# Attention by pairs of heads with turned scores in F32R, head norm and modulation pairs beside it

## The chip, the cores and the metric

The kernel runs as one program on one core of a Trainium2 chip. Its time is the device time of an execution in microseconds (us); lower is better. TensorE is called PE here, its loads of the stationary operand PEld, VectorE is DVE, ScalarE is ACT, GpSimd is POOL and the engine that issues most of the DMAs is SP. SBUF is the working memory, PSUM the eight banks into which PE writes.

## The reference, cut to what matters

Two layers over 512 latent tokens and 256 context tokens of width 1024. The first (even) layer has a bidirectional chunked gated DeltaNet with four heads beside an attention with eight query heads, two key and value heads and a head size of 64; the concatenated outputs go through one output projection. The second layer has a short gated convolution. Each layer ends with a gated MLP. Every block's input is modulated by vectors that come from the conditioning vector `c` through `mod_w`, a matrix of 1024 by 6144 for each layer. The change concerns these parts:

```python
def gqa_softmax(q, k, v):            # q 512 x 8 heads x 64; k, v: 768 x 2 heads x 64
    s = einsum('bqkgd,bskd->bkgqs', q, k) * HD ** -0.5
    p = softmax(s, axis=-1)
    return einsum('bkgqs,bskd->bqkgd', p, v)

def dn_output(o, gate, w_norm):      # after the DeltaNet, head by head
    return rms_norm(o, w_norm) * silu(gate)

y = concatenate([dn_output(...), gqa_softmax(...)]) @ w_out
mod = split(silu(c) @ mod_w[layer] + mod_b[layer], 6)
```

The gains of the query and key norms are drawn around 8, so that scores are large and the exponentials need their row maxima subtracted.

## The kernel before, in words

Activations lie turned: channels on the 128 partitions, tokens along the free dimension. Every weight matrix is loaded in units of 256 columns. ACT copies a unit to a high part in F32R, the matmul's single-pass 32-bit format, DVE subtracts to make the low part, and PE multiplies in three F32R terms: high by high, high by low, low by high (`mm3`, lines 556 to 562, for the projections and the MLPs). Each engine has one program written out by hand; semaphores order them, and an engine that waits holds up everything behind it in its program. The weights come through a ring of slots, `w_raw`, `w_hi` and `w_lo`, two each.

The order of the even layer is: input projection; DeltaNet (twelve chunk and direction steps in six rounds, up to line 950); a short stage that turns the values and norms and gates the DeltaNet's heads; attention; output projection (`out_units`, from line 1088). Four engines work through these together.

The stage between DeltaNet and attention: PE turns the values (line 957); ACT squares the four heads (line 1433), PE sums the squares over partitions (line 963), ACT takes the root, DVE the reciprocal (line 2026), PE spreads the result over the rows (line 969), DVE multiplies by norm and gate (lines 2032 and 2035), ACT and DVE split the result into high and low parts for the output projection (lines 1441 and 2038). PE runs matmuls without a result (`warm`, line 952) while it waits.

Attention goes in 32 steps, head by head and within a head by blocks of 128 queries. In a step PE multiplies the queries by all 768 keys in plain F32 (lines 1007 and 1008; an F32 matmul is two instructions in the trace), queries on the partitions. DVE takes the row maximum from PSUM (line 2065); ACT takes the exponential with the negative maximum as bias and the row sum as its accumulator (line 1465); DVE multiplies by the reciprocal of the sum (line 2047). PE turns the block's probabilities in six transposes (line 980); ACT and DVE copy them out of PSUM as high and low parts (`PTh`, line 1451, and `PTl`, line 2053). When a head's four blocks are there, PE multiplies the values by them in F32R over the following steps (lines 991 to 993, 18 matmuls of 512 columns to a head). Step i's scores go into one of two pairs of PSUM banks, so that two steps are under way.

Between the steps eleven column pairs of `mod_w` (256 columns each, called mod pairs) are multiplied by `c` and summed: SP loads a pair into a free ring slot, ACT multiplies eight blocks of 128 by 256 by their part of `c` (`products`, line 1309), POOL adds them in three instructions (`mod_parts`, line 2283), and PE sums over partitions (`mod_columns`, line 579). The step of each is set by `mod_block` (line 217). The column sums of all early pairs and of these lie in PSUM bank 7.

After the last step PE runs the last head's values, and then the first unit of the output projection, whose weights ACT and DVE split in attention's steps 16 and 33. `norm_weights` (line 1985) turns the sums into the norm weights that the output projection's evictions need.

Of the kernel before, what the change touches and what calls it, by code (L numbers as in the profile page):

```python
# [12 lines left out]
P = 128  # L13
# [40 lines left out]
def hybrid_trunk(nc, A, out):  # L54
    ctx = ExitStack()
    with ctx:
# [116 lines left out]
        PTh = [view(region(f"PTh{i}", NT * SEQ, a0, F32R), "p (n t) -> p n t", t=SEQ) for i, a0 in enumerate((88, 57))]  # L173
        PTl = [view(region(f"PTl{i}", NT * SEQ, a0, F32R), "p (n t) -> p n t", t=SEQ) for i, a0 in enumerate((100, 69))]
        prob = [region(f"prob{i}", ALL, a0) for i, a0 in enumerate((81, 84, 54))]
        stat = region("att_stat", 4 * 32, 112)
        Vh = view(region("Vh", NT * P, 114, F32R), "p (n t) -> p n t", t=P)
        Vl = view(region("Vl", NT * P, 117, F32R), "p (n t) -> p n t", t=P)
# [38 lines left out]
        def mod_block(i, lag):  # L217

            return [j for j in range(ATT0, LATE) if 5 * (j - ATT0) // 2 + 2 + lag == i]

        def slot_of(j):

            if j < LATE:
                return (3, 5, 1)[(j - ATT0) % 3]
            return 1 + (j - LATE) % 2 if j < SC0 else 1 + (j - SC0) % 4
# [17 lines left out]
        def column_bank(j):  # L243

            return 7 if j < LATE else 1
# [135 lines left out]
        def rope_tile(e):  # L381
            return aq[:, e, :] if e < 4 else ak[:, CTX:ALL]

# [8 lines left out]
        def _(sp):  # L392
# [25 lines left out]
            def load_mod_pair(j):  # L418
# [11 lines left out]
                if j == LATE:  # L430
                    sp.wait_ge(sem("pv"), A_HEADS)
# [58 lines left out]
            sp.wait_ge(sem("mod_done"), 2 * LATE)  # L490
# [60 lines left out]
        def _(pe):  # L551
# [25 lines left out]
            def mod_column(b, m, acc):  # L577

                mm(bank(b, 1, 16 + m), acc, ones[:, 0:1], start=True, stop=True).then_inc(sem("mod_done"), 1)

            def mod_columns(pairs):
                for j in pairs:
                    if j < LATE:
                        pe.wait_ge(sem("mod_acc"), acc_c(j))
                    else:
                        pe.wait_ge(sem("late"), late_sums(j))
                    acc = macc[:, j % 6, :] if j < EARLY else slot_tile(j)[:, 0, :] if j < LATE else sums_tile(j)
                    for part in range(2):
                        mod_column(column_bank(j), 16 + 2 * j + part, acc[:, part * P:(part + 1) * P])
# [314 lines left out]

            pe.wait_ge(sem("dn_ready"), 1)
# [15 lines left out]
            for s in range(NT):  # L921
# [4 lines left out]
                if more:  # L926
                    for d in range(2):
                        turned_product(k + 2 + d, 0)
                for d in range(2):
                    new_values(k + d)  # L930
                scores(k + 1)
                if more:
                    for d in range(2):
                        halves(k + 2 + d)
                outputs(k)
                state(k)
                if more:
                    for d in range(2):
                        turned_product(k + 2 + d, 1)
                outputs(k + 1)  # L940
# [1500 lines left out]
```

## Time and profile before

Three timed executions gave 1671.56, 1676.91 and 1680.54 us.

| | us |
|---|---|
| median of the timed executions | 1676.91 |
| span of the profiled execution, first to last instruction | 1674.9 |
| median less span | 2.0 |
| end of the DeltaNet's last result (DVE line 1891, start 484.11, 0.70 long) | 484.8 |
| first score matmul of attention (PE line 1007) | 501.96 |
| first matmul of the output projection (PE line 1104) | 644.66 |

The page lists one execution. A busy share is the time in which an engine had an instruction running; a matmul's record holds its way through the array too, so that the distance between two starts, and not the length of one, tells how fast matmuls follow each other. The granted clock of PE is given as a share of full speed: 1.0 is 2.4 GHz and 0.5 is 1.2 GHz. The chain of waits is followed back from the last instruction, at each step to what released it. A group of instructions is listed with its line, engine, output and inputs, shape, count, busy time and mean, and then with the engine's idle time ahead of it and what ended that.

### The profile page before, as it was taken

What the parts mean: (1) busy time and instruction counts of PE and PEld (TensorE: products, weight loads), DVE (VectorE), ACT (ScalarE), POOL (GpSimd) and SP (SyncE); (2) the same over time, 40 slices, a digit from 0 to 9 for tenths busy, and PEclk for the clock granted to TensorE, in tenths of its full rate; (3) what the DMA queues carried; (4) which work ended last, traced back from release to release, by engine and by line L of the source; (5) the groups of instructions that cost most, each with busy time, mean ns of one, the idle gap of its engine ahead of it and who ended that gap; (6) DMA issues with size and microseconds to landing.
All of it is one profiled execution on the core that took longest, in us unless ns stands there. A gap on an engine that the chain in (4) does not pass through costs nothing.

```text
span 1674.9 us, 19524 instructions
## 1 busy us (share of the span) xinstructions
PE 1569.7 (94%) x7778; PEld 1278.5 (76%) x7778; DVE 892.0 (53%) x1203; ACT 668.5 (40%) x1044; POOL 291.1 (17%) x206
## 2 busy tenths in 40 slices
PE   8899896689998899999999999999999999999997
PEld 2688786578975567788888888778887788888886
DVE  2645523876557775765554434475676644444222
ACT  2443536301227673354433322255532443443221
POOL 3028602334623342200000002000012000000000
PEclk9899899679999899999999999999998999999999
DMA  9325600000021215224422222346522222332221
GB/s 345 102 88 176 176 23 16 1 1 1 1 76 58 94 51 151 76 76 151 144 85 97 95 92 91 101 151 201 176 76 74 78 91 87 98 100 94 92 91 51
DMA packets 153909, 160.20 MB, mean 96 GB/s; under 512 B 11383, under 2 KB 151144, under 8 KB 152808
## 3 DMA queue, kind: packets, MB, share of 16 engines
q1 hardware_dynamic: 153344, 158.95, 29.7%
q8 instruction: 53, 0.87, 0.2%
q10 hardware_dynamic: 488, 0.18, 0.0%
q14 instruction: 24, 0.20, 0.0%
HBM read 157.03 MB, written 2.10 MB: 95 GB/s over the span
## 4 chain that ended last, share of the span: by engine, by line
PE 79%; DVE 11%; ACT 4%; POOL 3%; issue 2%; DMA 0%; SPq 0%; DVEq 0%; ACTq 0%; POOLq 0%
PE ps L559 18%; PE ps L560 18%; PE ps L561 18%; POOL mod_raw_e L2283 2%; DVE sub_prod L1826 1%; DVE blocks_inv L1829 1%; PE ps L1026 1%; PE ps L617 1%; PE ps L952 1%; PE ps L980 1%; PE ps L1007 1%; PE ps L1027 1%; PE ps L1028 1%; DVE w_lo L1617 1%; PE ps L675 1%
## 5 line engine op out<-in xcount | busy, mean ns | idle before, releaser
L1617 DVE TENSOR_TENSOR w_lo<-w_raw,w_hi 128x2048 fp32r<-128x2048 f32 x100 | 233.7, 2337 | 456.7 <-ACT w_hi L1255 456.7
L559 PE MATMUL ps<-h_hi,w_hi 128*128 128x512 f32 x968 | 380.3, 393 | 2.2 <-DVE w_lo L1617 2.2
L560 PE MATMUL ps<-h_lo,w_hi 128*128 128x512 f32 x968 | 379.0, 392 | 0.0
L561 PE MATMUL ps<-h_hi,w_lo 128*128 128x512 f32 x968 | 378.8, 391 | 0.0
L1255 ACT ACTIVATE w_hi<-w_raw 128x2048 fp32r<-128x2048 f32 x100 | 191.3, 1913 | 260.0 <-PE ps L561 225.2
L559 PEld LDWEIGHTS ps<-h_hi,w_hi 128*128 128x128 f32 x968 | 183.3, 189 | 40.7 <-DVE w_lo L1617 2.7
L561 PEld LDWEIGHTS ps<-h_hi,w_lo 128*128 128x128 f32 x968 | 183.1, 189 | 38.6
L560 PEld LDWEIGHTS ps<-h_lo,w_hi 128*128 128x128 f32 x968 | 183.4, 189 | 37.7
L559 PE MATMUL ps<-mid_hi,w_hi 128*128 128x512 f32 x338 | 133.8, 396 | 0.0
L561 PE MATMUL ps<-mid_hi,w_lo 128*128 128x512 f32 x338 | 132.4, 392 | 0.0
L560 PE MATMUL ps<-mid_lo,w_hi 128*128 128x512 f32 x338 | 132.2, 391 | 0.0
L2395 POOL TENSOR_TENSOR sum_acc_y<-sum_acc_y,sum_y 128x512 f32<-128x512 f32 x18 | 25.3, 1407 | 591.7 <-ACT sum_y L1491 591.7
L561 PEld LDWEIGHTS ps<-mid_hi,w_lo 128*128 128x128 f32 x338 | 63.9, 189 | 13.7
L2395 POOL TENSOR_TENSOR tmp<-tmp,tmp 128x512 f32<-128x512 f32 x6 | 7.8, 1293 | 380.6 <-ACT tmp L1487 380.6
L560 PEld LDWEIGHTS ps<-mid_lo,w_hi 128*128 128x128 f32 x338 | 63.9, 189 | 13.0
L559 PEld LDWEIGHTS ps<-mid_hi,w_hi 128*128 128x128 f32 x338 | 63.8, 189 | 12.8
L2283 POOL TENSOR_TENSOR mod_raw_e<-mod_raw_e 128x1024 f32<-128x1024 f32 (+1 forms) x24 | 57.3, 2387 | 85.7 <-ACT mod_raw_e L1309 84.7
L2283 POOL TENSOR_TENSOR mod_raw_c<-mod_raw_c 128x1024 f32<-128x1024 f32 (+2 forms) x33 | 49.6, 1502 | 94.6 <-ACT mod_raw_c L1309 92.8
L2085 DVE TENSOR_SCALAR y<-ps,post_w 128x512 f32<-128x512 f32 x32 | 24.0, 749 | 72.4 <-ACT tmp L1487 30.3
L1539 ACT ACTIVATE mid_hi<-tmp 128x512 f32 (+1 forms) x44 | 27.1, 633 | 66.4 <-DVE tmp L2189 66.4
L1532 ACT ACTIVATE tmp<-tmp 128x512 f32<-128x512 f32 x44 | 27.8, 633 | 62.8 <-DVE tmp L2171 62.2
L1274 ACT ACTIVATE h_hi<-tmp,modv 128x512 fp32r<-128x512 f32 x32 | 23.1, 724 | 64.9 <-DVE tmp L2144 57.0
(360 smaller groups left out, 2751.7 us busy)
## 6 DMA issues: line engine op xcount, KB each, us to landing
w_raw<-in_ffn_w_up SPq DMA_DIRECT2D x44, 1024.0 KB, 5.1
w_raw<-in_ffn_w_down SPq DMA_DIRECT2D x16, 896.0 KB, 4.7
mod_raw_e<-in_mod_w SPq DMA_DIRECT2D x12, 1024.0 KB, 5.3
w_raw<-in_sc_w_in SPq DMA_DIRECT2D x12, 1024.0 KB, 5.2
mod_raw_c<-in_mod_w SPq DMA_DIRECT2D x11, 1024.0 KB, 5.2
mod_raw_s<-in_mod_w SPq DMA_DIRECT2D x11, 1024.0 KB, 7.8
w_raw<-in_hyb_w_in SPq DMA_DIRECT2D x9, 1024.0 KB, 7.8
mod_raw_a<-in_mod_w SPq DMA_DIRECT2D x8, 1024.0 KB, 16.0
```

Of the source, the lines that this page charges most:

```text
L559: mm(dst, hi, xh[:, k0 + k, :], start=first and k == 0, stop=False)
L560: mm(dst, hi, xl[:, k0 + k, :], start=False, stop=False)
L561: i = mm(dst, lo, xh[:, k0 + k, :], start=False, stop=last and k == nk - 1)
L617: i = mm(bank(n)[0:2], cvec[:, k, :], mraw_a[k][:, n * SEQ:(n + 1) * SEQ], start=k == 0, stop=k == KC - 1)
L1255: nc.scalar.activation(whi[s][:, :], raw[s][:, :], ACT.Copy).then_inc(sem("w_hi"), 1)
L1274: nc.scalar.activation(out_[:, c, :], (ctmp if hb == 0 else tmp)[c % 2][:, 0:n], ACT.Identity, bias=shift(c)).then_inc(sem("h_hi"), 1)
L1532: nc.scalar.activation(tmp[2 * par + r][:, :], tmp[2 * par + r][:, :], ACT.Silu).then_inc(sem("sg"), 1)
L1539: nc.scalar.activation(mid_hi[:, bass.ds(2 * i + (2 * j0 + r), 1), :].rearrange("p c t -> p (c t)"), tmp[2 * par + r][:, :], ACT.Copy).the ...
L1617: V.tensor_tensor(wlo[s][:, :], raw[s][:, :], f32(whi[s][:, :]), ALU.subtract).then_inc(sem("w_lo"), 1)
L2085: V.tensor_scalar(y[:, t, :], b, pw, None, ALU.mult).then_inc(sem("yev"), 1)
L2283: G.tensor_tensor(dst, a, b, ALU.add).then_inc(sem("mod_acc"), 1)
L2395: G.tensor_tensor(a[:, :], a[:, :], q[t % 2][:, :], ALU.add).then_inc(sem("ya"), 1)
```

## The change

Scores are turned: keys stand on the partitions and queries along the free dimension, so that the exponentials come out in the layout which the values' matmul needs and the transposes go. Heads h and h+4 lie in the two halves of the 128 partitions and are taken as a pair. There are four pairs and six blocks of 128 keys, 24 items; PE multiplies each half of the partitions for itself, into a bank of its own, in three F32R terms.

As the maximum of a query now lies across partitions, the scores are also computed the other way round, for the maxima alone (`row_fill`: 8 for a pair, each with 6 matmuls of 64 rows and 384 columns; DVE reduces two banks, `row_max`). POOL builds the negative maxima as a diagonal (`peak_diag`), and a matmul of ones by that diagonal subtracts them from the turned scores within PSUM. Half of the partitions of the values' stationary operand hold ones, so that the values' matmul yields the row sums too; the division comes at the end of a pair (`sums_turned`, `inverse_sums`, `inverse_rows`, `heads_normed`). ACT takes each exponential twice, once into F32R and once into F32, and POOL subtracts the two to make the low part.

The mod pairs' products move from ACT to DVE, in place, as a chain of multiply and multiply-add, and the three POOL additions go. The head norm moves into the 24 items, and the `warm` matmuls of this stage go. POOL and ACT split queries and keys into high and low parts in the DeltaNet's last rounds; the values' transposes and the first four row fills lie in its last round, between that round's own steps.

```diff
+            def row_fill(p, j, f):
+                n = 8 * p + 2 * j + f
+                if n == 0:
+                    pe.wait_ge(sem("XF"), 2 * NT)
+                else:
+                    pe.wait_ge(sem("mx"), maxima(n))
+                if f == 0:
+                    pe.wait_ge(sem("qk"), p + 2)
...
+                for i, (q, k) in enumerate(((aq_hi, ak_hi), (aq_lo, ak_hi), (aq_hi, ak_lo))):
+                    for half, r in enumerate(HALF):
+                        m = mm(bank(2 + half, 384), q[r, p, qs], k[r, ks], start=i == 0, stop=i == 2)
+                m.then_inc(sem("sc"), 1)
+            def scores_turned(g):
+                p, n = divmod(g, NT)
+                b = 4 * (g % 2)
...
+                if g >= 2:
+                    pe.wait_ge(sem("pexp"), 2 * (g - 1))
+                if n == 0:
+                    pe.wait_ge(sem("dg"), p + 1)
+                ks = slice(n * P, (n + 1) * P)
+                for i, (k, q) in enumerate(((ak_hi, aq_hi), (ak_hi, aq_lo), (ak_lo, aq_hi))):
+                    for half, r in enumerate(HALF):
+                        mm(bank(b + half), k[r, ks], q[r, p, :], start=i == 0, stop=False)
+                for half in range(2):
+                    m = mm(bank(b + half), one_r[:, :], diag[p % 2][:, half * SEQ:(half + 1) * SEQ], start=False, stop=True)
+                m.then_inc(sem("st"), 1)
+            def values(g):
+                p, n = divmod(g, NT)
+                pe.wait_ge(sem("PT"), g + 1)
...
+                for half in range(2):
...
+                    b, cols = bank(6 + half), slice(half * SEQ, (half + 1) * SEQ)
+                    mm(b, Vh[half][:, n, :], PTh[g % 4][:, cols], start=n == 0, stop=False)
+                    mm(b, Vh[half][:, n, :], PTl[g % 4][:, cols], start=False, stop=False)
+                    mm(b, Vl[half][:, n, :], PTh[g % 4][:, cols], start=False, stop=n == NT - 1).then_inc(sem("pv"), 1)
```

PE's loop, with `MOD_SLOTS = (2, 4, 5, 8, 10, 11, 14, 16, 17, 19, 21)` and `mod_block(g, lag)` the pair whose slot plus lag is g:

```diff
+            for g in range(NITEM + VALUE_LAG):
+                p, n = divmod(g, NT)
+                fills = p + 1 < NPAIR and n < 4
+                if g < NITEM:
+                    scores_turned(g)
+                columns = mod_block(g, 1)
+                if columns or 12 <= g < 16:
+                    pe.wait_ge(sem("mx"), maxima(fills_before(g)))
+                if 12 <= g < 16:
+                    head_sums(g - 12)
+                if columns and g >= 16:
+                    pe.wait_ge(sem("osd"), 1)
+                mod_columns(columns)
+                if fills:
+                    row_fill(p + 1, n, 0)
+                if g >= VALUE_LAG:
+                    values(g - VALUE_LAG)
+                if fills:
+                    row_fill(p + 1, n, 1)
+                if p in (1, 2, 3) and n == 4:
+                    sums_turned(p - 1)
+                if p in (1, 2, 3) and n == 5:
+                    inverse_rows(p - 1)
+                if 18 <= g < 22:
+                    head_rows(g - 18)
```

ACT, DVE and POOL:

```diff
+            def exponentials(g):
+                act.wait_ge(sem("st"), g + 1)
...
+                nc.scalar.activation(PTh[g % 4][:, :], b, ACT.Exp, scale=HD ** -0.5).then_inc(sem("pexp"), 1)
+                if g >= 2:
+                    act.wait_ge(sem("PT"), g - 1)
+                nc.scalar.activation(prob[g % 2][:, :], b, ACT.Exp, scale=HD ** -0.5).then_inc(sem("pexp"), 1)
+            def mod_mac(j):
+                t, c0 = mraw_c[slot_of(j)], 9 * (j - ATT0)
+                dve.wait_ge(sem(f"mod_in{slot_of(j)}"), landed(j))
+                for k in range(KC):
+                    c = cvec[:, k, 0:1]
+                    if k < 2:
+                        i = V.tensor_scalar(t[:, k, :], t[:, k, :], c, None, ALU.mult)
+                    else:
+                        dve.wait_ge(sem("mod_mac"), c0 + k - 1)
+                        i = V.scalar_tensor_tensor(out=t[:, k % 2, :], in0=t[:, k, :], scalar=c, in1=t[:, k % 2, :],
+                                                   op0=ALU.mult, op1=ALU.add)
+                    i.then_inc(sem("mod_mac"), 1)
+                dve.wait_ge(sem("mod_mac"), c0 + KC)
+                V.tensor_tensor(t[:, 0, :], t[:, 0, :], t[:, 1, :], ALU.add).then_inc(sem("mod_mac"), 1)
+            for g in range(NITEM):
+                p, n = divmod(g, NT)
+                fills = p + 1 < NPAIR and n < 4
+                if fills:
+                    row_max(p + 1, n, 0)
+                if g in (12, 18):
+                    heads_lo(p - 2)
+                for j in mod_block(g, 0):
+                    mod_mac(j)
+                if fills:
+                    row_max(p + 1, n, 1)
+                    if n == 3:
+                        row_peak(p + 1)
+                if p and n == 4:
+                    inverse_sums(p - 1)
...
+                if p and n == 5:
+                    heads_normed(p - 1)
+                if 18 <= g < 22:
+                    gated(g - 18)
+                if 20 <= g:
+                    gated_lo(g - 20)
+            split_lo(U_WOUT, 0)
+            for g in range(NITEM):
+                if g % NT == 5 and g < NITEM - 1:
+                    peak_diag(g // NT + 1)
+                pool.wait_ge(sem("pexp"), 2 * (g + 1))
+                G.tensor_tensor(PTl[g % 4][:, :], prob[g % 2][:, :], f32(PTh[g % 4][:, :]), ALU.subtract).then_inc(sem("PT"), 1)
```

The output projection's first unit now takes the channels in the order in which the heads come (`MIX_DONE`), with the last pair's division between its channels; its weights are split only after the gated heads are done, as the slot of its high part holds the DeltaNet's output until then. SP loads the second unit once nine of the eleven pairs are summed. The later stages keep their work.

## Rows read from the trace of the kernel before

**Rows 1.** The page: the chain that ended last, by engine, share of the span.

```profile
PE 79%; DVE 11%; ACT 4%; POOL 3%; issue 2%; DMA 0%; SPq 0%; DVEq 0%; ACTq 0%; POOLq 0%
```

**Rows 2.** Busy time by stretch (start to end, length, then each engine).

```profile
485.00:502.00 17.00, 16.02 (x81) 10.74 (x81) 6.80 (x11) 6.23 (x11) 0.00 (x0) 0.90 0.39 124
502.00:645.00 143.00, 125.62 (x520) 81.16 (x521) 102.75 (x173) 98.03 (x196) 49.55 (x33) 0.93 0.21 67
```

**Rows 3.** The chain in order of time, 430 to 503: start, length, what.

```profile
484.11 0.70 DVE oT L1891
...
489.25 6.10 PE ps L952 x10
...
501.96 1.12 PE ps L1007 x2
```

**Rows 4.** Groups of instructions, 502 to 645, by line and shape: PE.

```profile
L1007 PE MATMUL ps<-ak,aq 64*128 64x512 f32 x64 | 36.7, 654 | 0.5 <-DVE oT L2035 0.5
L980 PE MATMUL ps<-const,prob 128*128 128x128 f32 x192 | 29.2, 292 | 14.4 <-DVE PTl L2053 13.7 <-DVE att_stat L2045 0.7
```

**Rows 5.** The same groups: DVE, ACT and POOL.

```profile
L2065 DVE TENSOR_REDUCE att_stat<-ps 128x1 f32<-128x768 f32 x32 | 30.5, 953 | 17.4 <-PE ps L1008 17.3
L2053 DVE TENSOR_TENSOR PTl<-ps,PTh 128x768 fp32r<-128x768 f32 x32 | 30.5, 952 | 13.8 <-ACT PTh L1451 13.8
L1465 ACT ACTIVATE prob<-ps,att_stat 128x768 f32<-128x768 f32 x32 | 28.6, 894 | 5.4 <-DVE att_stat L2067 5.3
L2283 POOL TENSOR_TENSOR mod_raw_c<-mod_raw_c 128x1024 f32<-128x1024 f32 x11 | 26.0, 2360 | 92.8 <-ACT mod_raw_c L1309 92.8
L1617 DVE TENSOR_TENSOR w_lo<-w_raw,w_hi 128x2048 fp32r<-128x2048 f32 x2 | 4.6, 2292 | 2.6 <-ACT w_hi L1255 2.6
L1255 ACT ACTIVATE w_hi<-w_raw 128x2048 fp32r<-128x2048 f32 x2 | 3.8, 1912 | 0.0
```

**Rows 6.** PE in order of time: start, length, instruction; half clock, then full.

```profile
641.16 0.63 PE L992 MATMUL ps<-PTl,Vh 128*128 128x512 f32 x1
641.59 0.63 PE L993 MATMUL ps<-PTh,Vl 128*128 128x512 f32 x1
...
644.66 0.39 PE L1104 MATMUL ps<-mix_hi,w_hi 128*128 128x512 f32 x1
644.88 0.39 PE L1105 MATMUL ps<-mix_lo,w_hi 128*128 128x512 f32 x1
```

**Rows 7.** PE in order of time: halves of the columns in turn, then whole width.

```profile
278.27 1.09 PE L737 MATMUL ps<-const,item_dev 128*64 128x128 f32 x16
...
495.74 1.61 PE L969 MATMUL ps<-const,head_dev 128*128 128x128 f32 x13
```

**Rows 8.** DVE in order of time, 357.9 to 360: two instructions that follow directly.

```profile
358.30 0.41 DVE L1855 TENSOR_TENSOR dn_xt<-dn_xt,ps 128x256 f32<-128x256 f32 x1
358.63 0.41 DVE L1857 TENSOR_TENSOR dn_x<-dn_x,ps 128x256 f32<-128x256 f32 x1
```

**Rows 9.** DVE, then POOL, in order of time, 340.5 to 346.2.

```profile
341.14 1.50 DVE L1826 TENSOR_TENSOR sub_prod<-blocks_inv,blocksT 128x135 f32<-128x135 f32 x1
342.67 1.50 DVE L1829 TENSOR_TENSOR blocks_inv<-blocks_inv,sub_prod 128x135 f32<-128x135 f32 x1
344.20 1.52 DVE L1826 TENSOR_TENSOR sub_prod<-blocks_inv,blocksT 128x156 f32<-128x156 f32 x1
345.75 0.32 DVE L1829 TENSOR_TENSOR blocks_inv<-blocks_inv,sub_prod 128x156 f32<-128x156 f32 x1
...
340.93 1.55 POOL L2324 TENSOR_TENSOR dn_xt<-blocksT,const 128x512 f32<-128x512 f32 x1 [8.30 <-PE ps L790]
342.44 3.10 POOL L2324 TENSOR_TENSOR dn_x<-blocks,const 128x512 f32<-128x512 f32 x2
```

**Rows 10.** Groups of instructions, 485 to 502: the gating of the heads.

```profile
L2032 DVE SCALAR_TENSOR_TENSOR oT<-oT,vec,ps 128x512 f32<-128x512 f32 x4 | 3.0, 743 | 5.0 <-PE ps L969 5.0
L2035 DVE TENSOR_TENSOR oT<-oT,gT 128x512 f32<-128x512 f32 x4 | 2.8, 692 | 0.1
```

More of the change, by code:

```diff
@@ new lines, in sums_turned, with inverse_rows @@
+            def sums_turned(p):
+                pe.wait_ge(sem("ov"), 4 * (p + 1))
+                pe.wait_ge(sem("mx"), maxima(8 * min(p + 3, NPAIR)))
+                if p == 2:
+                    pe.wait_ge(sem("on"), 7)
+                if p == 3:
+                    pe.wait_ge(sem("hn"), 12)
+                for j in range(NL):
+                    i = tr(bank(3, P, j * P), att_s[:, j * P:(j + 1) * P], ident)
+                i.then_inc(sem("hn"), 1)
+            def inverse_rows(p):
+                pe.wait_ge(sem("hn"), 4 * p + 2)
+                for j in range(NL):
+                    for half, r in enumerate(HALF):
+                        c = 2 * j + half
+                        i = mm(bank(3, P, j * P)[r], isum[:, c:c + 1].to_broadcast([P, HD]), ident, start=True, stop=True)
+                i.then_inc(sem("hn"), 1)
@@ new lines, in head_sums, with head_rows @@
+            def head_sums(h):
+                pe.wait_ge(sem("osq"), 2 * h + 1)
+                for j in range(NL):
+                    i = mm(bank(2, 1, 448 + NL * h + j), osq[:, j * P:(j + 1) * P], ones[:, 0:1], start=True, stop=True)
+                i.then_inc(sem("osq"), 1)
+            def head_rows(h):
+                if h == 0:
+                    pe.wait_ge(sem("osd"), 2)
+                    pe.wait_ge(sem("hn"), 8)
+                else:
+                    pe.wait_ge(sem("on"), 2 * h - 1)
+                for j in range(NL):
+                    i = mm(bank(3, P, j * P), odev[:, NL * h + j:NL * h + j + 1].to_broadcast([P, P]), ident,
+                           start=True, stop=True)
+                i.then_inc(sem("osd"), 1)
@@ L997, in _ @@
[L997 to L1015 removed]
+            for j in range(2, NL):
+                for f in range(2):
+                    row_fill(0, j, f)
@@ new lines, in _ @@
+                if s == 4:
+                    act.wait_ge(sem("ex"), 4 * NT)
+                    act.wait_ge(sem("inv"), 6)
+                    for i in range(3):
+                        operand_hi(i)
+                if s == 5:
+                    for i in range(3, 5):
+                        operand_hi(i)
+            act.wait_ge(sem("V"), 1)
+            act.wait_ge(sem("rp"), 2 * NT)
+            for half, r in enumerate(HALF):
+                nc.scalar.activation(Vh[half][:, :, r], bank(0, ALL).rearrange("p (n t) -> p n t", t=P)[:, :, r],
+                                     ACT.Copy).then_inc(sem("V"), 1)
@@ L1952, in _ @@
                 V.tensor_tensor(vnb[1][:, :, :], pbank(5), per(6, CHUNK_ORDER[1][s], 1), ALU.mult).then_inc(sem("vn1"), 1)
+                if not more:
+                    row_max(0, 0, 1)
                 intra(k + 1)
@@ L1959, in _ @@
                 rope(s)
+                if not more:
+                    row_max(0, 1, 0)
                 out_part(k)
                 new_state(k)
+                if not more:
+                    row_max(0, 1, 1)
                 if s < 2:
@@ L2062, in _ @@
[L2062 to L2077 removed]
+            dve.wait_ge(sem("gate"), HEADS)
```

402 lines of the change are left out of this document (225 added, 177 removed).

## The prediction

> **What bounds the kernel now.** I read the chain of waits first. Over the whole span 79% of it is PE and 11% DVE [rows 1]: PE is the engine to free. Then I read it in order of time where the change works. The DeltaNet's last result on DVE ends at 484.8 (484.11 + 0.70), attention's first scores start at 501.96, and the first matmul of the output projection starts at 644.66 [rows 3, 6]. So the change plays in 644.7 - 484.8 = 159.9 us: 17.2 of turning, norm and gating, with PE on 6.1 us of empty matmuls in the chain, and 142.7 of attention. By the busy times of stretches, PE has 125.6 of attention's 143.0 us, DVE 102.8, ACT 98.0, POOL 49.6, at a granted clock of 0.93 [rows 2]. A step takes 143 / 32 = 4.5 us. The transposes waited 14.4 us, nearly all for DVE [rows 4]: attention is PE's, with a loop of four engines close behind.
>
> **Prices.** At full clock (2.4 GHz) F32R matmuls of 512 columns start 0.22 us apart, at half clock (1.2 GHz) 0.43 [rows 6]. The scores are F32: a block's first 512 columns held the chain 1.12 us [rows 3], and four times the F32R distance, my estimate of their time in the array, is 0.88. The other 0.24 holds the change from whole to half rows and the way through the array; I take 0.1 for each such change.
>
> Do the two halves of the rows run side by side? No row shows halves of the rows. Sixteen matmuls on halves of the columns took 1.09 us, 13 of whole width 1.61 [rows 7]: 0.07 against 0.12 each, so column halves do. I take row halves to do so too, by this nearest row; the other end is one after the other. The Trainium skill (TensorE: Matmul & The Clock Gate, section Packing small matmuls) says that matmuls in different row groups overlap; no run here shows it yet.
>
> **PE.** An item's scores: 3 x 0.22 for the two halves, 2 x 0.22 for the maxima: 1.1, with a change 1.2. Values: 6 x 0.22 = 1.3, with a change 1.4. A row fill: 3 x 0.75 x 0.22 = 0.5, with a change 0.6. Four items of a pair carry two fills, two carry none: 4 x 3.8 + 2 x 2.6 = 20.4. Columns, turned sums and inverse rows add some 1.2 (transposes are 29.2 us for 192 [rows 4], 0.15 each). A pair is 21.6 us of PE, against eight old steps, 36.
>
> **DVE.** A reduction of 384 columns lies between 256 columns at 0.41 [rows 8] and 768 at 0.953 [rows 5]: 0.55, so 1.1 after each fill. A mod pair is 9 instructions of 256 columns; two such follow each other by 0.33 [rows 8]: 3.0, with its end 3.2.
>
> **ACT and POOL.** An exponential of 1024 columns, from 0.894 for 768 [rows 5]: 1.1, so 2.2 an item, beside PE's 2.6 to 3.8. ACT loses its products, so it stays under PE. POOL's subtraction is 1024 columns with two inputs, as the group of 2.36 us [rows 5]; with the diagonal, 7 x 2.4 = 17 us a pair. Alone, all this fits under PE.
>
> **What is late next: POOL and DVE on the same memory.** From 340.9 to 345.6 three POOL instructions ran back to back, and three DVE instructions of 135 and 156 columns took 1.50, 1.50 and 1.52 us; the next of 156 columns, with POOL done, took 0.32 [rows 9]. So a DVE instruction whose inputs both lie in SBUF stood until POOL's ended, and POOL took the next turn at once. One with an input in PSUM did not suffer: `PTl` kept a mean of 952 ns over 32 [rows 5] while POOL was busy for 49.6 of the 143 us [rows 2]. The new mod pairs are of the first kind, seven of their nine instructions, and POOL now works half of the time beside them. The Trainium skill (SBUF — State Buffer, section Who interferes with whom) says the same: two SBUF inputs on DVE contend with a GpSimd that reads SBUF, and PE and ACT wait for nobody. By that rule the old products on ACT were free of this, and the new ones are not.
>
> PE waits for this in program order: the columns of a mod pair stand one item behind its slot, ahead of the fills and values, and everything on PE queues behind them. I take one POOL instruction per mod pair, 3.2 + 2.4 = 5.6 us; the ends are none (3.2) and two (8.0), as 8.0 us span two of POOL's turns.
>
> - Slot at a pair's third item: DVE does a row maximum, the mod pair, a row maximum, 1.1 + 5.6 + 1.1; PE has values, a fill and scores meanwhile, 1.4 + 0.6 + 1.2. It waits 4.6.
> - Slot at the fifth: DVE starts 1.25 after the last fill, PE has 1.2 + 1.4 + 0.5 + 1.2: waits 2.55.
> - Slot at the sixth: DVE starts when PE goes on, with 0.3 of sums first; PE has 1.4 + 0.5 + 1.2: waits 2.8.
>
> Together 10 us: a pair takes 31.6. The first pair has no values in two items and no division: 28.3. The last has no fills, and DVE sets it: two mod pairs 11.2, four heads at 0.74 + 0.69 + 0.69 for the gate and the low part [rows 10] 8.5, other heads' work 2, and two more turns of POOL 4.8: 26.5. Sum 28.3 + 31.6 + 31.6 + 26.5 = 118.0.
>
> **Before and behind.** The DeltaNet's last round gets the values' turns (6 x 0.15) and four fills with 4 x 1.1 of maxima on DVE, between steps that wait for DVE, and the first fill waits for POOL's low parts: 3 us of it on the path (ends 1 and 6). The other four fills run one after the other, 4 x 1.7 = 6.8, and the diagonal takes 2.4. First scores at 484.8 + 3 + 6.8 + 2.4 = 497.0. The 17.2 us of norm and gate are gone; they are in the last pair's DVE time. After the last scores: exponentials 2.2, then the unit's two halves, 1.91 on ACT and 2.29 on DVE [rows 5], which the items hid before and no longer can: 6.4. The last pair's division lies between channels of the first unit, 6 x 0.22 = 1.3 us of PE each: hidden, up to 3 us if not. The new wait before the second weight load is for nine pairs in place of eleven: earlier, and I take nothing for it, as the unit is still split only after the first one.
>
> **Clock.** PE fell to half speed at places in the old stage, on average to 0.93 [rows 2]. It will wait more often now; I take 0.9 over some 80 us of PE work: 8 us (ends 0 and 14).
>
> **Sum.** 497.0 + 118.0 + 6.4 + 8 = 629.4 in place of 644.7: 15.3 us less. The profiled span of 1674.9 becomes 1659.6; with the 2.0 us that the median has over the span, 1661.6, against 1676.91.
>
> **Rivals.**
>
> A, slower. POOL's subtraction meets each mod pair twice: waits per pair 7.0 + 5.0 + 5.2 = 17.2 in place of 10, so 38.8 us a pair, and with the first and last lengthened likewise (35.5 and 33.7) 146.8, 28.8 more than forecast. PE is then busy for 21.6 / 38.8 = 56%, and I take 14 us for the clock in place of 8. That gives 1696, or 1688 if the low clock falls into PE's waits. It beats the old kernel down to a pair of about 35.5 us. For it: in rows 9 POOL got every turn. Against: POOL runs dry when PE waits.
>
> B, much faster. POOL stands back while DVE's chain goes through, its instructions following each other without a gap, as POOL has several us of slack before its values are due. Waits per pair 2.8; pairs 21.1 + 24.4 + 24.4 + 21.7 = 91.6: 26.4 less, 1635. For it: the values come two items behind. Against: in rows 9 one DVE instruction was let through at a time.
>
> C, no change. The row halves run one after the other: scores + 0.66, fills + 0.5, 8 us a pair of PE time, of which the waits for mod pairs swallow 3: 5 a pair, 17 in all: 1679. Against: rows 7.
>
> **Chances and range.** Forecast 0.40 (1650 to 1676 by its own terms), A 0.26, B 0.25, C 0.09. A measurement of this kernel tells about 0.5% from no change, 8.4 us: 1668.5 to 1685.3. Below it lie B and three quarters of the forecast's case, 0.56; within it the rest of that case, most of C and a little of A, 0.20; above it 0.24. With cases of both signs the range goes from near B to near A: 1632 to 1694.
>
> **What would show it.** Right: scores of two halves starting within a few hundredths of a us; multiply-adds of the mod pairs in two kinds, under 0.5 us and above 2, the long ones ending with a POOL subtraction; PE's longest waits at the mod columns for the mod pairs, some 10 us a pair; first scores near 497 and the output projection near 629. Wrong: mod instructions all short (B); more than 35 us a pair with PE's clock under 0.85 (A); halves 0.2 us apart (C); or PE waiting most for the exponentials or the subtraction itself, which I cost at nothing because values run two items behind.

## The result, and the profile after

The changed kernel is slower: 1697.72 us median (four runs, 1687.34 to 1705.04) against 1674.24 beside it, a ratio of 1.014 with a 95% interval of 1.0109 to 1.0171. Forecast were 1661.6, so 36 us are to be explained. The profiled execution, 1705.04 us with a span of 1703.2, is the longest of the four; a second profile (1702.2 us) is read below beside it.

The first row is the page's chain by engine, the answer to [rows 1]; the others are busy times by stretch, the answer to [rows 2], with the stretch from the first scores to the first matmul of the output projection cut at the first scores of each pair of heads.

```profile
PE 78%; DVE 14%; ACT 3%; POOL 2%; issue 2%; DMA 0%; SPq 0%; DVEq 0%; ACTq 0%; POOLq 0%
485.00:502.00 17.00, 9.30 (x59) 6.42 (x59) 7.51 (x16) 0.51 (x2) 7.24 (x9) 0.75 0.40 125
502.00:664.00 162.00, 125.75 (x643) 87.44 (x641) 109.72 (x176) 65.64 (x79) 65.86 (x27) 0.84 0.20 63
499.86:538.40 38.54, 27.84 (x130) 18.07 (x130) 24.93 (x37) 11.64 (x12) 16.93 (x7) 0.77 0.12 39
538.40:579.70 41.30, 32.73 (x166) 22.14 (x165) 27.50 (x47) 14.29 (x17) 16.50 (x8) 0.80 0.23 74
579.70:620.10 40.40, 33.40 (x200) 23.93 (x198) 26.48 (x49) 18.82 (x23) 17.05 (x8) 0.92 0.25 79
620.10:663.90 43.80, 33.84 (x162) 24.59 (x160) 30.71 (x46) 20.79 (x27) 15.39 (x7) 0.84 0.18 54
```

First scores stand at 499.86 (497.0 in the second profile; forecast 497.0), the output projection starts at 663.9 where it was forecast at 629.4. Nearly the whole error lies in these 164.1 us. I split such a stretch in three: PE's waits are its length less PE's busy time; the record of the granted clock says which parts ran at 1.2 GHz, and half of PE's busy time in them is what they cost; the rest is PE's work at 2.4 GHz. Here that is 36.3 of waits, 23.5 lost at half clock, 104.3 of work.

The groups of DVE, POOL and ACT in the stage (busy us, mean ns), and what PE waited for (us in total, times, longest):

```profile
L2216 DVE SCALAR_TENSOR_TENSOR mod_raw_c<-mod_raw_c,cvec 128x256 f32<-128x256 f32 x66 | 35.5, 603 | 0.0
L2213 DVE TENSOR_SCALAR mod_raw_c<-mod_raw_c,cvec 128x256 f32<-128x256 f32 x22 | 18.9, 898 | 0.0
L2220 DVE TENSOR_TENSOR mod_raw_c<-mod_raw_c 128x256 f32<-128x256 f32 x11 | 14.8, 1347 | 0.4
L2633 POOL TENSOR_TENSOR PTl<-prob,PTh 128x1024 fp32r<-128x1024 f32 x24 | 59.9, 2494 | 93.5 <-ACT prob L1584 93.5
L1581 ACT ACTIVATE PTh<-ps 128x1024 fp32r<-128x1024 f32 x24 | 24.5, 1023 | 103.8 <-PE ps L987 103.8
```

```profile
PE ps L618 <- DVE mod_raw_c L2220: 15.1, 8, 2.5
PE ps L618 <- DVE att_top L2068: 11.8, 2, 5.9
PE ps L985 <- POOL peak_diag L2625: 3.4, 1, 3.4
PE ps L1223 <- DVE w_lo L1764: 3.2, 1, 3.2
```

PE stands at the columns of the mod pairs (L618), as forecast, never for the exponentials and only 0.5 us in all for the subtraction. The chain of waits shows one such wait in order of time (start, length, what), and POOL's record the same microseconds:

```profile
554.02 0.74 PE ps L960 x4
554.76 0.02 issue
554.78 1.02 DVE att_top L2068 x2
555.80 0.52 DVE mod_raw_c L2213 x2
556.33 4.51 DVE mod_raw_c L2216 x6
560.84 0.02 issue
560.86 2.44 DVE mod_raw_c L2220
563.31 0.94 DVE att_top L2068 x2
564.25 0.04 issue
564.29 1.01 PE ps L618 x4
```

```profile
556.08 2.49 POOL L2633 TENSOR_TENSOR PTl<-prob,PTh 128x1024 fp32r<-128x1024 f32 x1 [2.01 <-ACT prob L1584]
560.48 2.55 POOL L2633 TENSOR_TENSOR PTl<-prob,PTh 128x1024 fp32r<-128x1024 f32 x1 [1.91 <-ACT prob L1584]
```

The third of the nine mod instructions stood until POOL's first subtraction ended at 558.57 and took 2.6 us; five ran at 0.475; the last stood until POOL's second ended at 563.03 and took 2.44. Only then came the row maximum for which the next fill and the columns waited: PE stood from 558.4 to 564.3, and its columns then ran at half clock (1.01 us for four; 0.45 in the third pair, at full).

### The profile page after: what moved, and what is told of

It reads as the page before. It is cut to its first block, busy times and chain, and to the rows that moved or that the text cites. A ratio compares the mean times of both kernels' runs of the same rounds, so it can differ in the third digit from the quotient of the medians.

```text
span 1703.2 us, 19649 instructions
## 1 busy us (share of the span) xinstructions
PE 1572.3 (92%) x7896; PEld 1287.4 (76%) x7896; DVE 904.5 (53%) x1220; ACT 635.5 (37%) x926; POOL 318.1 (19%) x211
## 4 chain that ended last, share of the span: by engine, by line
PE 78%; DVE 14%; ACT 3%; POOL 2%; issue 2%; DMA 0%; SPq 0%; DVEq 0%; ACTq 0%; POOLq 0%
PE ps L598 19%; PE ps L600 19%; PE ps L599 19%; DVE mod_raw_c L2216 2%; DVE sub_prod L1979 1%; PE ps L960 1%; DVE blocks_inv L1982 1%; PE ps L1140 1%; PE ps L658 1%; PE ps L1142 1%; PE ps L1141 1%; DVE mod_raw_c L2213 1%; DVE w_lo L1764 1%; PE ps L618 1%; PE ps L1162 1%
## 5 line engine op out<-in xcount | busy, mean ns | idle before, releaser
L600 PEld LDWEIGHTS ps<-h_hi,w_lo 128*128 128x128 f32 x968 | 183.4, 189 | 38.5
L600 PE MATMUL ps<-mid_hi,w_lo 128*128 128x512 f32 x338 | 132.4, 392 | 0.0
L2633 POOL TENSOR_TENSOR PTl<-prob,PTh 128x1024 fp32r<-128x1024 f32 x24 | 59.9, 2494 | 93.5 <-ACT prob L1584 93.5
L1581 ACT ACTIVATE PTh<-ps 128x1024 fp32r<-128x1024 f32 x24 | 24.5, 1023 | 103.8 <-PE ps L987 103.8
L2293 DVE TENSOR_SCALAR y<-ps,post_w 128x512 f32<-128x512 f32 x32 | 23.9, 748 | 65.3 <-ACT sum_y L1638 31.4
L2068 DVE TENSOR_REDUCE att_top<-ps 128x1 f32<-128x384 f32 x64 | 32.7, 551 | 48.6 <-PE ps L960 48.5
```

The lines of the kernel that those rows point to most:

```text
L600: i = mm(dst, lo, xh[:, k0 + k, :], start=False, stop=last and k == nk - 1)
L1581: nc.scalar.activation(PTh[g % 4][:, :], b, ACT.Exp, scale=HD ** -0.5).then_inc(sem("pexp"), 1)
L2068: V.tensor_reduce(top[:, c:c + 1], bank(2 + half, 384), AX.X, ALU.max).then_inc(sem("mx"), 1)
L2633: G.tensor_tensor(PTl[g % 4][:, :], prob[g % 2][:, :], f32(PTh[g % 4][:, :]), ALU.subtract).then_inc(sem("PT"), 1)
```

## The experiments

All ratios are to the kernel before, run on the same chip; times of a stage are of one profiled execution.

**1. POOL's subtraction made short.**

```
-    G.tensor_tensor(PTl[g % 4][:, :], prob[g % 2][:, :], f32(PTh[g % 4][:, :]), ALU.subtract)
+    q = slice(0, 2 * SEQ if g < 4 else P)
+    G.tensor_tensor(PTl[g % 4][:, q], prob[g % 2][:, q], f32(PTh[g % 4][:, q]), ALU.subtract)
```

> From the fifth item on POOL subtracts 128 of the 1024 columns of an item; the other low parts keep old values. The changed kernel's stage, first scores to first output-projection matmul, is 164.1 us: 104.3 of PE work at full clock, 23.5 lost at half clock, 36.2 of PE waits. Theory 1 (POOL and DVE block one another): the two-input multiply-adds have no one to wait for, a mod pair falls from 6.2 to about 4.1 us, PE's waits to 16 to 20 us, and the clock's loss by some 8: 25 to 30 us less than the changed kernel, a ratio to the kernel before of 0.996 to 1.000. Rival (the wait is the mod chain's own length and its place in DVE's order): waits stay above 28 us, ratio 1.008 or more.

Ratio 1.0006 (0.9977 to 1.0034). The stage took 139.0 us: 103.7 work, 17.0 lost at half clock, 18.3 waits. From the second mod pair on all subtractions beside a mod pair are short: these ten took 4.1 us on the mean, against 6.2 for the eleven in the changed kernel; DVE's instructions and their order are the same. The one that met no POOL instruction at all took 3.44 us (at 587.71). Three took 5.1 to 5.2 because they still stood behind a diagonal, whose length the edit leaves alone.

```profile
L2216 DVE SCALAR_TENSOR_TENSOR mod_raw_c<-mod_raw_c,cvec 128x256 f32<-128x256 f32 x66 | 30.1, 522 | 0.0
L2213 DVE TENSOR_SCALAR mod_raw_c<-mod_raw_c,cvec 128x256 f32<-128x256 f32 x22 | 9.9, 491 | 0.0
L2220 DVE TENSOR_TENSOR mod_raw_c<-mod_raw_c 128x256 f32<-128x256 f32 x11 | 8.7, 791 | 0.4
```

The blocking of DVE by POOL's long subtraction is thus worth 25 us of the stage in these profiles (23 us by the medians, 1697.72 and 1674.36) and, within the intervals, the whole of the loss against the kernel before. That PE waited for the subtraction's result is no rival: 0.5 us in the changed kernel. But the blocking is not the whole reason why there was no gain: with most of it gone the change comes out even, not 15 us ahead.

**2. The mod chains left out.**

```
-                for k in range(KC):
...
                 V.tensor_tensor(t[:, 0, :], t[:, 0, :], t[:, 1, :], ALU.add).then_inc(sem("mod_mac"), 1)
```

> Of each of the eleven mod pairs on DVE only the last addition stays; the eight multiplications are left out. Theory 1: PE's waits in the stage fall from 36 to under 12 us, and if the low clock follows from the waits (theory 2) its loss falls from 23.5 to 8 or less: 35 to 42 us less than the changed kernel, ratio 0.989 to 0.993. Rival (the low clock belongs to the new form of PE's work, half rows and many short matmuls, and not to the waits): waits go, the loss at half clock stays near 20, ratio 0.998 or more. If the new row maxima and fills were what PE waits for, waits stay above 20.

Ratio 0.9908 (0.9877 to 0.9939). Stage 116.1: 105.1 work, 2.0 at half clock, 9.0 waits. In the busy-time row of its stage the number behind POOL's is PE's granted clock:

```profile
493.40:609.60 116.20, 107.17 (x649) 75.22 (x649) 54.30 (x88) 65.16 (x79) 63.39 (x27) 0.98 0.28 87
```

The same half-row fills and scores run at 0.98 when nothing makes PE stand, so the low clock is not a matter of their form. And the fills and maxima alone, with no chain between them, cost PE little in waits: 2.6 of the 9.0 us at the maxima, and 2.1 at the later diagonals, which are built from them.

**3. Empty matmuls in PE's waits.**

```
                 columns = mod_block(g, 1)
+                if columns and g + 1 < NITEM:
+                    pe.wait_ge(sem("pexp"), 2 * g)
+                    warm(4 * ((g + 1) % 2), 5 if n == 3 else 2)
```

> Ahead of the mod columns PE runs empty matmuls of 512 columns into a free score bank: five at a pair's fourth item, two at the others, in the place of its wait. Theory 2 (the clock falls because PE stands, and this is a cost of its own): the loss at half clock in the stage falls from 23.5 to about 10 us, the time by 8 to 13 us, ratio 1.006 to 1.009. Rival (the clock is not decided by these waits): loss unchanged, the empty matmuls delay PE by 0 to 8 us, ratio 1.014 to 1.019.

Ratio 1.0102 (1.0065 to 1.014), a little above the range named. Stage 157.5: 131.0 work with the empty matmuls, 11.3 at half clock, 15.1 waits. The loss at half clock halved as expected, but the empties filled 21 us of waits with 27 us of matmuls: some ran on after DVE was done. A gain in time isn't shown, as the interval overlaps that of the changed kernel (1.0109 to 1.0171). What this profile shows is that part of the clock's loss goes when PE's waits are filled.

**4. Columns an item later.**

```
-                columns = mod_block(g, 1)
+                columns = mod_block(g, 2)
```

> The columns of a mod pair stand two items behind its slot on PE in place of one; nothing else changes. Theory 1 (in DVE's order the next row maximum stands behind the mod chain, and PE's next row fill needs it): the 26.9 us of waits at the columns move to the row fills, 0 to 5 us gained, ratio to the kernel before 1.010 to 1.015. Rival (PE comes to the columns too early, a matter of one item): the waits at the columns go and none takes their place, 15 to 22 us gained with their clock, ratio 1.001 to 1.005.

Ratio 1.0116 (1.0078 to 1.0154); stage 165.8 with 39.0 of waits. The waits did not go: most of them moved to the fills (L960), behind the same row maxima:

```profile
PE ps L960 <- DVE att_top L2068: 15.8, 5, 5.9
PE ps L985 <- POOL peak_diag L2625: 6.0, 3, 3.4
PE ps L960 <- DVE att_n L2235: 5.2, 1, 5.2
PE ps L1040 <- DVE oT L2245: 4.7, 1, 4.7
```

So asking for the columns an item later doesn't help: PE then waits for the row maximum that stands behind the chain in DVE's order. An order of DVE with the maxima ahead of the chain was not run.

**5. The mod pairs as before: products on ACT, sums on POOL.**

```
+                for j in mod_block(g, 0):      # ACT, after the exponentials of item g
+                    for k in range(KC):
+                        nc.scalar.activation(t[:, k, :], t[:, k, :], ACT.Copy, scale=cvec[:, k, 0:1])
+                for j in mod_block(g, 0):      # POOL, after the subtraction of item g
+                    for n, m in enumerate((4, 2, 1)):
+                        G.tensor_tensor(t[:, 0:m, :], t[:, 0:m, :], t[:, m:2 * m, :], ALU.add)
-                for j in mod_block(g, 0):      # DVE
-                    mod_mac(j)
-                columns = mod_block(g, 1)
+                columns = mod_block(g, 3)
```

> One part of the change undone: the mod pairs are again products on ACT (eight of about 0.5 us) and three sums on POOL (2.35, 1.28 and 0.73 us), with their columns three items behind; POOL goes on subtracting from SBUF. Theory 1: DVE is free, PE's waits fall from 36 to about 15 us and the clock's loss to about 9; stage 125 to 132 us, ratio 0.990 to 0.997. Rival: POOL, with 60 us of subtractions, 48 of sums and 8 of diagonals, 116 us, now sets the pace, and an item with a mod pair holds it 6.9 us against PE's 4.4: stage 138 or more, ratio 0.999 to 1.005.

Ratio 1.0039 (1.0018 to 1.006), stage 147.1 with 26.4 of waits, 16.1 of them for the diagonals: the rival. POOL was busy for 116.2 of the 147.2 us, and the diagonal, on which the next pair's scores wait, stood behind a subtraction and three sums in its order:

```profile
523.07 4.74 POOL L2621 TENSOR_TENSOR PTl<-prob,PTh 128x1024 fp32r<-128x1024 f32 x2
527.77 4.49 POOL L2628 TENSOR_TENSOR mod_raw_c<-mod_raw_c 128x1024 f32<-128x1024 f32 x3
532.22 1.90 POOL L2613 TENSOR_TENSOR peak_diag<-const,att_peak 128x1024 fp32r<-128x1024 f32 x1
534.26 0.80 PE L985 MATMUL ps<-aq_hi,ak_hi 64*128 64x512 f32 x2 [7.09 <-POOL peak_diag L2613]
```

That I had not seen: I asked whether POOL's work fits beside PE's and not what queues in it.

**6. One pair's maxima for all.**

```
-                fills = p + 1 < NPAIR and n < 4
+                fills = False
-    pool.wait_ge(sem("mx"), 17 * (p + 1))
+    pool.wait_ge(sem("mx"), 17)
```

> The row fills and row maxima of the second to fourth pair of heads are left out; all pairs subtract the first pair's maxima, and the exponentials are scaled down by 64 so that none overflows. The mod chains stay on DVE. This takes 17.6 us from PE (24 fills of 0.735) and 26 from DVE. Theory 1 (the mod chains are the wait, whoever stands behind them): two chains of 6.2 us beside two items of 3 us still leave 7 to 9 us of waits a pair; stage 124 to 134 us, ratio 0.989 to 0.996. Rival (the new fills and maxima, in lockstep between PE and DVE, are what PE waits for): waits under 12 us, stage 105 to 112, ratio 0.977 to 0.984.

Ratio 0.9946 (0.993 to 0.9963), stage 124.5: 88.8 work, 12.5 at half clock, 23.2 waits, of which 14.8 at the columns behind the chains. The chains are a wait with or without the exact maxima. Dropping the maxima saved 15.5 us of PE's work, and of waits and clock 24 us besides: the rival may name a part of it, as a maximum behind a chain is one more thing that PE waits for; this run doesn't tell the two apart.

**7. The mod pairs moved, the subtraction out of PSUM.** The rows so far point to it: DVE was held only in instructions whose tensors all lie in SBUF, never in the row maxima out of PSUM, and in experiment 5 POOL was full as long as it subtracted.

```
-    nc.scalar.activation(prob[g % 2][:, :], b, ACT.Exp, scale=HD ** -0.5)
+    nc.scalar.activation(b, b, ACT.Exp, scale=HD ** -0.5)
+    def low_parts(g):                               # DVE, ahead of the maxima of item g + 1
+        V.tensor_tensor(PTl[g % 4][:, :], bank(4 * (g % 2), 2 * SEQ), f32(PTh[g % 4][:, :]), ALU.subtract)
-    mod_mac(j)                                      # DVE
+    G.tensor_tensor(t[:, 0:what, :], t[:, 0:what, :], bc(cvec[:, 0:what, 0], UW), ALU.mult)   # POOL, 8 or 4 blocks
+    G.tensor_tensor(t[:, 0:m, :], t[:, 0:m, :], t[:, m:2 * m, :], ALU.add)                    # m = 4, 2, 1
+    nc.scalar.activation(t[:, k, :], t[:, k, :], ACT.Copy, scale=cvec[:, k, 0:1])             # ACT, 12 of a trio's 24
```

The edit also moves the slots, takes the columns in the slot's own item, and lets the scores of an item wait for the subtraction out of their bank. The columns then stand where they stood in the changed kernel or one item beside it, so the "later on PE" of the expectation holds only for the last mod pair.

> The second exponential goes back into its PSUM bank, DVE subtracts out of PSUM (so its inputs are no longer both in SBUF), and the mod pairs are made by POOL (products and sums) with half of the products on ACT, their columns later on PE. Theory 1: DVE has 3.3 us beside PE's 4.4 us of an item with fills, PE's waits fall from 36 to about 10 us and the clock's loss to about 10: stage 125 us in place of 164, ratio to the kernel before 0.988 to 0.993. Rivals: POOL, with 22 us of work for a pair of heads, or ACT with 20, sets the pace and PE waits as much as before, ratio 1.00 to 1.01; or the score banks, now held until DVE has subtracted, hold PE for 1 us an item, ratio 1.003.

Ratio 0.9922 (0.9889 to 0.9956); stage 124.3: 104.0 work, 9.3 at half clock, 11.0 waits. The subtraction ran at 1215 ns on DVE while POOL was busy for 78 of the 124 us, with all 24 between 1194 and 1225 ns:

```profile
L2227 DVE TENSOR_TENSOR PTl<-ps,PTh 128x1024 fp32r<-128x1024 f32 x24 | 29.2, 1215 | 3.2 <-ACT ps L1593 3.2
```

Several things change at once here; what each of them is worth was not run by itself.

**8. The same, a column moved and three waits filled.** One of its columns met the wait for the norm's root (3.7 us of the 11.0 in item 17 of 24); it goes an item later. Seven empty matmuls stand ahead of the first scores.

```
-        MOD_SLOTS = (3, 4, 6, 9, 10, 12, 15, 16, 18, 20, 23)
+        MOD_SLOTS = (3, 4, 6, 9, 10, 12, 15, 17, 18, 20, 23)
+                    warm(4, 1)        # before each of four row fills
+                    warm(4, 3)        # before the first scores
```

> The version with the mod pairs on POOL and ACT and the subtraction out of PSUM, with two things more: empty matmuls in PE's waits ahead of the first scores (one ahead of each of four row fills, three ahead of the first item), and the columns of one mod pair an item later, off the wait for the norm's root that stood 3.7 us in the third pair. Theory 2 (the low clock follows a wait): the half-speed stretch of 23.9 us that began at 487.9 shrinks below 10 us and the one at 580 goes; with the wait, 6 to 10 us less than without, ratio 0.986 to 0.989. Rival (the clock is not moved by this): 0 to 4 us less, ratio 0.990 to 0.993.

Ratio 0.9842 (0.9795 to 0.9888): 1644.63 us, faster than both kernels, and more than the 6 to 10 us below experiment 7 that were expected (17 by the medians, 13 by the ratios). The busy times of its stage and PE's longest waits:

```profile
492.00:605.50 113.50, 105.36 (x649) 74.05 (x649) 72.19 (x101) 80.04 (x115) 79.53 (x45) 1.00 0.27 84
PE ps L971 <- DVE att_top L2088: 2.3, 2, 1.2
PE ps L998 <- DVE PTl L2231: 1.9, 3, 1.0
PE ps L1238 <- DVE w_lo L1784: 1.5, 1, 1.5
```

The clock is 1.00 over the whole stage, and PE has 105 of its 113.5 us.

**9. The same without the empty matmuls.**

> As the best version, but without its empty matmuls: only the one pair of columns an item later. Theory 2 (the clock falls after PE's standing ahead of the first scores, and stays low for some 24 us): half speed again from about 488 to 512, 6 us lost there; ratio 0.987 to 0.991, some 5 us more than with the empty matmuls. Rival (the low clock in the third pair's wait was what counted): no low stretch, ratio 0.983 to 0.986 as with them.

Ratio 0.9866 (0.9831 to 0.9902), stage 115.0, 2.0 at half clock. The half-speed stretch of 23.9 us of experiment 7 didn't come back in this execution; one of 10.2 us began at 493.3, mostly ahead of the first scores (499.6), where experiment 8 has none. By the ratios most of the step from 7 to 8 is the moved column, though its interval touches that of 7; whether the empties add anything stays open.

**10 and 11. Both kernels once more**, for what lies behind the stage.

> The kernel before once more, for a second profile of what lies behind the first output-projection matmul. The changed kernel has 1039.3 us there, the kernel before 1030.2 (994.8 of work at full clock, 13.6 lost at half clock, 20.9 of waits). If the 9 us belong to the change, this profile has 1029 to 1032 again; if they are the clock's variation from run to run, it has up to 1036, with 17 to 20 us lost at half clock.

> The changed kernel once more, for the same. If the 9 us belong to the change, its part behind the first output-projection matmul is again 1037 to 1041; if they are the clock's variation, 1032 to 1041 with 14 to 20 us lost at half clock. The stage itself should again be 160 to 168 us, with 33 to 39 us of waits and 18 to 26 lost at half clock.

The kernel before repeated its 1030.2 us and its 13.7 at half clock. The changed kernel had 1034.2 in place of 1039.3; in both its profiles the work is 2 us and the waits 0.5 us more than before's, and the loss at half clock 14.9 and 20.3. So 2.5 us there belong to the change (the last pair's sums and inverse rows are now in the first unit), the rest, 1 to 7 us, is the clock, whose loss there ranges from 10.2 (experiment 9) to 20.5 (experiment 2) over the profiles of the changed kernel and its variants. Its stage was 169.2 us, with 39.3 of waits and 25.9 at half clock, stage and waits a little above what was expected.

All stages side by side, us of one profiled execution (before: from 501.96 to 644.66):

```
                      stage   work   at half clock   waits   ratio
before                142.7  116.0       9.3          17.4
changed               164.1  104.3      23.5          36.3   1.014
changed, again        169.2  104.1      25.9          39.3
1 short subtraction   139.0  103.7      17.0          18.3   1.0006
2 no chains           116.1  105.1       2.0           9.0   0.9908
3 empties             157.5  131.0      11.3          15.1   1.0102
4 columns later       165.8  103.1      23.7          39.0   1.0116
5 products back       147.1  103.4      17.3          26.4   1.0039
6 one maximum         124.5   88.8      12.5          23.2   0.9946
7 moved               124.3  104.0       9.3          11.0   0.9922
9 and a column        115.0  105.1       2.0           7.9   0.9866
8 and empties         113.3  105.4       0.0           8.0   0.9842
```

## Why the prediction was wrong, step by step

The forecast's stage was 118.0 + 6.4 + 8 = 132.4 us. Taken apart in the same way it held 81.6 of PE's work (24 x 2.6 + 24 x 0.6 + 4 x 1.2), 42.8 of waits (118.0 - 81.6, and the tail's 6.4) and 8 of clock. Measured: 104.3, 36.3 and 23.5. The 31.7 us more are +22.7, -6.5 and +15.5.

**PE's work: the step that failed first.** "An item's scores ... with a change 1.2. Values ... 1.4. A row fill ... 0.6." At full clock the trace has these (start, length, what):

```profile
552.50 0.40 PE L985 MATMUL ps<-aq_hi,ak_hi 64*128 64x512 f32 x2
552.74 0.40 PE L985 MATMUL ps<-aq_lo,ak_hi 64*128 64x512 f32 x2
552.97 0.39 PE L985 MATMUL ps<-aq_hi,ak_lo 64*128 64x512 f32 x2
553.29 0.73 PE L987 MATMUL ps<-peak_diag,one_r 128*128 128x512 f32 x2
553.95 0.44 PE L960 MATMUL ps<-ak_hi,aq_hi 64*128 64x384 f32 x2
554.23 0.33 PE L960 MATMUL ps<-ak_hi,aq_lo 64*128 64x384 f32 x2
554.40 0.34 PE L960 MATMUL ps<-ak_lo,aq_hi 64*128 64x384 f32 x2
554.67 0.50 PE L1000 MATMUL ps<-PTh,Vh 128*128 128x512 f32 x1
555.00 0.39 PE L1001 MATMUL ps<-PTl,Vh 128*128 128x512 f32 x1
555.24 0.39 PE L1002 MATMUL ps<-PTh,Vl 128*128 128x512 f32 x1
...
556.90 0.40 PE L985 MATMUL ps<-aq_hi,ak_hi 64*128 64x512 f32 x2
```

From scores to scores it is 4.40 us, not 3.8: 0.79 to the maxima, 0.66 to the fill, 0.72 to the values, and 2.23 for values and second fill. The number of changes of form was right, four an item. The pitch was 0.23 and not 0.22, which makes some 0.15 of the 0.6. But a change costs 0.2 and not 0.1, as the matmul at the change and the one behind it both come 0.1 late: the maxima 0.32 behind the last scores, in a fill 0.28 and then 0.17, in the values 0.33 and then 0.24 (without a change: 0.23, and 0.17 for the 384 columns of a fill). That is the other 0.4. I had taken 0.1 from one difference of two estimates. Over 24 items and 24 fills these come to 88.1 us in place of 76.8 (24 x 2.94 + 24 x 0.73). The other 16 us of work are the small ones, for which I had 4.8. Counted from start to start in experiment 8, which has the full clock throughout, they come to 17: 4.8 of columns, 4.7 of turned sums and inverse rows, and 7.7 of the norm's sums and rows for the gated heads, which the change moves into the stage. These last I had booked as DVE's alone, and the others at half of what they take. Every profile of this PE order has 103 to 105 us of work, so this term is measured nine times over.

**The clock: mis-sized by three.** "I take 0.9 over some 80 us of PE work: 8 us (ends 0 and 14)." It was 23.5 and 25.9, beyond the upper end; the mean granted clock of the stage was 0.83 and 0.81. The table shows what goes with it: 2 us or less where PE waits under 10, 9 to 17 where it waits 11 to 26, 23 to 26 where it waits 36 to 39. Experiment 2 shows that the same matmuls keep the clock when they needn't wait, experiment 3 that matmuls without use in the waits halve the loss. I had put the clock at a fifth of the waits (8 to 42.8), from the old stage's mean clock; in the changed kernel's two profiles it is two thirds (23.5 to 36.3, 25.9 to 39.3).

**The waits at the columns: the mechanism right, the sum a little high.** Ten us a pair of heads were forecast there, 4.6, 2.6 and 2.8 for the three slots. PE waited 9.0, 9.5 and 7.5 for the mod pairs of the first three pairs (5.9, 5.9 and 3.0 of it at the first slot, the 3.0 at the norm's sums, L1029, which wait for the same maximum), and 3.8 in the last. All its waits were 10.7, 8.6, 7.0 and 6.3 in the four pairs and 3.7 behind the last scores. That DVE would set the last pair at 26.5 us was wrong: up to the end of its scores it took 34.1, with 21.4 of PE's work and 6.4 of clock. A mod pair was forecast at 5.6 with one POOL instruction met, and was 6.2: some 3.4 alone (not 3.2: multiply-adds start 0.40 apart, not the 0.33 of [rows 8]), and of eleven six were held once, five twice, by a subtraction or a diagonal: between the forecast's one and rival A's two. Experiment 1 shows that POOL's subtraction is the cause. The Trainium skill (SBUF — State Buffer, section Who interferes with whom) names the same pair of engines; it also says that a scaling of one SBUF operand can take both ports, and here too the trace agrees: L2213, with one SBUF tensor and a scalar for each partition, took 0.34 us alone and up to 2.47 beside POOL.

**The halves: right.** The two halves of a score started mostly 3 to 4 ns apart in the records, and three pairs of halves took 0.79 us to the next form. Rival C is out. The Trainium skill (TensorE: Matmul & The Clock Gate, section Packing small matmuls) has about 4 ns for this, and the trace agrees.

**Before, behind, tail.** DeltaNet's last result came 4.5 us later in the first profile (489.28 for 484.8; forecast 3), 0.8 later in the second, and 2.9 earlier in experiment 2, whose work is the same up to there: what the change adds to that round can't be read from these. First scores came within 3 us of the forecast. From the last scores' last matmul (654.2) it was 9.7 us to the output projection, not 6.4. The chain has the unit's two halves as forecast (1.91 and 2.29), but ahead of them not the exponentials:

```profile
657.74 1.86 DVE mix_lo L2253
659.63 1.93 ACT w_hi L1378
661.58 2.30 DVE w_lo L1764
```

The halves wait for the low part of the gated heads (`mix_lo`), and that stands behind values, the third pair's inverse rows and its division: 5.4 us where I had 2.2. Behind the stage I had put nothing; it is 2.5 us and the clock.

**The rivals.** Rival A named the time, 1688 to 1696 (how the 1688 comes about isn't worked out there), and its sign came true: 38.5 to 41.3 us in the first three pairs and a clock of 0.83. But it doesn't add up as A had it: A needed 17.2 us of waits a pair, and there were fewer than 11. That it came out near the measured time is luck, since PE's work, which all my cases shared, and the clock (14 in A) were both too low. A range made by varying one doubtful mechanism, with a common error beneath, is too narrow; with PE's real work even rival B would not have come to 1635: experiment 2, which leaves the chains out altogether, took 1655.48.

**The change itself.** It takes 11.7 us of PE's work out of the stage (116.0 to 104.3); some 5.2 of these were ten empty matmuls (L952) early in the old stage. The changed kernel gave this back with 18.9 us of waits and 14.2 of clock. In experiment 8, where little stands in PE's way, the stage is 29.4 us shorter than the old one, in near equal parts of work (10.6), waits (9.4) and clock (9.3), and the kernel 1.6% faster.

## What to carry to other kernels

When an engine off the path is given work with both inputs in SBUF, look for who else reads SBUF in those microseconds, and what the bound engine needs that queues behind it: the cure was not to wait at another place but to give each engine inputs that don't meet (here PSUM for DVE, with the chains taken off it as well). Price a wait of PE by what its clock loses as well, from stretches of the same kernel where PE waits. And count an item's time from start to start with every change of the array's form and every small matmul that the change brings along, before any rival is priced on top of it.

## What the runs showed of the hardware

- A scaling on DVE with one SBUF input, 256 columns in F32, was held up by POOL like the additions: 1.57 to 2.47 us in place of 0.34 in four of eleven mod pairs, as in the two scalings at 576.61, which took 1.82 and 2.47. The row maxima and the subtraction with an input in PSUM kept 0.55 and 1.215 us beside a busy POOL.
- POOL itself lost less: 2.39 us for a subtraction alone (at 551.67), 2.49 and 2.55 for the two that held DVE at 556 and 560. Three of the 24 took 2.95 to 2.96, as at 573.28; there the last multiply-adds kept their 0.475 us beside its first 0.75 us, and only the addition behind them stood.
- A change between matmuls on half of the rows and on all of them delayed two matmuls by 0.1 us each, at full clock.
